# An encoder layer with routed experts: router fed from the turned residual, choices tile by tile, attention as one sequence

**Trace summary.** The page is one execution under the profiler, slowest core; times in us unless marked ns, Lnnn a source line. Parts: engine busy times, 40 slices in busy tenths (PEclk is TensorE's granted clock), DMA queues, the critical chain, the costliest instruction groups (busy, mean ns, idle before and its releaser), DMA issues.

```text
span 1537.2 us, 21381 instructions
## 1 busy us (share of the span) xinstructions
PE 1470.3 (96%) x7240; PEld 1193.3 (78%) x7240; DVE 1226.7 (80%) x1222; ACT 996.3 (65%) x828; POOL 375.7 (24%) x231
## 2 busy tenths in 40 slices
PE   5999999968999999999999999999999999999996
PEld 5887777856688888888888888888888888888885
DVE  6544554367699999999999988999999999999884
ACT  4444464144377777777777767777777777777773
POOL 1128672010022222222222222222222222222221
PEclk9999799967999999999999999999999999999998
DMA  7102002355699999999999999999999999999981
GB/s 264 55 1 110 0 1 107 123 220 200 243 372 373 373 372 376 376 372 361 368 376 373 376 378 375 363 370 377 376 375 373 365 373 367 372 366 378 381 313 22
DMA packets 89035, 450.26 MB, mean 293 GB/s; under 512 B 9024, under 2 KB 10064, under 8 KB 56240
## 3 DMA queue, kind: packets, MB, share of 16 engines
q1 hardware_dynamic: 81040, 421.85, 70.9%
q0 software_dynamic: 7392, 25.96, 7.2%
q10 hardware_dynamic: 576, 2.10, 0.3%
HBM read 433.09 MB, written 16.78 MB: 293 GB/s over the span
## 4 chain that ended last, share of the span: by engine, by line
PE 92%; DVE 4%; ACT 2%; issue 1%; DMA 0%; POOL 0%; SPq 0%; DVEq 0%; ACTq 0%; POOLq 0%
PE ps L1467 69%; PE ps L1289 6%; PE ps L1389 3%; PE ps L1342 3%; PE ps L1327 2%; PE ps L1442 1%; PE ps L1481 1%; PE ps L1449 1%; PE ps L1455 1%; PE ps L1318 1%; DVE w_lo L1138 1%; ACT probs L632 1%; PE ps L1406 1%; PE ps L1501 0%; DMA gains_in_rows<-in_ffn_norm_g 0%
## 5 line engine op out<-in xcount | busy, mean ns | idle before, releaser
L1138 DVE TENSOR_TENSOR w_lo<-w,w_hi 128x2048 fp32r<-128x2048 f32 x384 | 860.5, 2280 | 0.2
L711 ACT ACTIVATE w_hi<-w 128x2048 fp32r<-128x2048 f32 x384 | 713.8, 1907 | 99.6 <-PE ps L1467 99.6
L1467 PE MATMUL ps<-w_hi,x_hi 128*128 128x512 f32 x1024 | 292.0, 407 | 0.5 <-DVE w_lo L1138 0.5
L1467 PE MATMUL ps<-w_lo,x_hi 128*128 128x512 f32 x1024 | 277.8, 393 | 0.0
L1467 PE MATMUL ps<-w_hi,x_lo 128*128 128x512 f32 x1024 | 277.2, 393 | 0.0
L526 POOL TENSOR_TENSOR tick<-half_pow 128x1 f32<-128x1 f32 x32 | 160.6, 5017 | 446.7 <-ACT y_tok L747 446.7
L1467 PEld LDWEIGHTS ps<-w_lo,x_hi 128*128 128x128 f32 x1024 | 194.5, 190 | 42.5
L1467 PEld LDWEIGHTS ps<-w_hi,x_lo 128*128 128x128 f32 x1024 | 194.1, 190 | 42.0
L1467 PEld LDWEIGHTS ps<-w_hi,x_hi 128*128 128x128 f32 x1024 | 184.5, 191 | 47.5 <-issue 14.5
L1467 PE MATMUL ps<-w_hi,act_hi 128*128 128x512 f32 x512 | 160.9, 395 | 4.9 <-DVE act_lo L1148 4.9
L1467 PE MATMUL ps<-w_hi,act_lo 128*128 128x512 f32 x512 | 160.3, 394 | 0.0
(11 more groups left out here) (239 smaller groups left out, 1578.3 us busy)
## 6 DMA issues: line engine op xcount, KB each, us to landing
w<-in_w SPq DMA_DIRECT2D x384, 1024.0 KB, 7.6
raw<-in_w_in SPq DMA_DIRECT2D x8, 1024.0 KB, 7.3
raw<-in_w_out SPq DMA_DIRECT2D x1, 4096.0 KB, 13.7
acc<-in_x SPq DMA_DIRECT2D x4, 512.0 KB, 5.0
hf_rows<-hf ACTq DMA_DIRECT2D x4, 512.0 KB, 5.7
out<-acc SPq DMA_DIRECT2D x4, 512.0 KB, 2.6
raw<-in_w_in SPq DMA_DIRECT2D x2, 512.0 KB, 7.8
x_tok<-hf_rows,g_idx POOLq DMA_INDIRECT x34, 8.0
```

Source lines behind the costliest of these rows:

```text
L711: act.activation(w_hi[slot(i, c) % HR][:, :], ring[slot(i, c)][:, :], ACT.Copy).then_inc(hi_done, 1)
L1138: dve.tensor_tensor(w_lo_at[slot(i, c)][:, :], at_c[:, :], w_hi[slot(i, c) % HR][:, :].bitcast(F32), ALU.subtract).then_inc(lo_done, 1)
L1467: last = pe.matmul(bank(b), lhs[:, k, :], rhs[:, cols], start=(begin and j == 0 and m == 0), stop=(end and j == len(pieces) - 1 and m == 2))
```

**Timings so far.**

| what | value |
|---|---|
| median of 3 runs | 1531.15 us |
| lowest and highest | 1526.55 and 1532.32 us |
| the profiled execution's own time | 1539.32 us |
| span of its profile | 1537.2 us |
| granted TensorE clock, mean | 0.969 |
| TensorE matmul busy | 1470.3 us (96%) |
| VectorE busy | 1226.7 us (80%) |
| ScalarE busy | 996.3 us (65%) |
| GpSimd busy | 375.7 us (24%) |

**Computes.**

```python
hn = rms_norm(x, attn_norm_g); proj = hn @ w_in            # 1024 -> 2304
out_a = windowed_sink_gqa(...)      # 8 heads, +-128 tokens, ALiBi, sink logit
out_b = dilated_attention(...)      # 8 heads, branches (128,1), (512,4), (2048,16), merged
x = x + concatenate([out_a, out_b]) @ w_out
hf = rms_norm(x, ffn_norm_g)
logits = hf @ w_router + b_router                           # 32 experts
top_v, top_i = top_k(logits, 4); gates = softmax(top_v)
# every token goes to its 4 experts:
a = hf[token] @ w1[e] + b1[e]; glu, lin = a[:, :1024], a[:, 1024:]
glu = minimum(glu, 7); lin = clip(lin, -7, 7)
act = glu * sigmoid(1.702 * glu) * (lin + 1)
x = x + sum over the 4 experts of gate * (act @ w2[e] + b2[e])
```

**Change tried.** Attention: the four iterations become one unrolled sequence on TensorE, ScalarE and VectorE, whose lead of scores and exponentials runs over the border between two iterations; the staging copies go, and TensorE reads the turned queries and keys directly; group b has a bias table tile of its own; group a's tables are made for 384 columns instead of 896; the reciprocal and the two heads' normalisation are placed at three different units; and the high part of w_out is copied in pieces of 512 columns.
Router: the residual rows x1 are turned and multiplied by w_router, which has been scaled by the norm's gain, and the logits are scaled by the row's norm factor as they are read; the turns of x1 and the router products stand between the halves of the output projection; the sum of squares is taken in halves; choices and masks are made tile by tile; the token numbers of the first list are found before the gates, and the gather's indices are written at once; gates, counts and the second list come behind the first low part. The split of the expert bias rows and the first bias product stand ahead of the gather's rows. The last tile of hf is stored behind two high parts of weights on ScalarE. The loads of the two norm gains are issued by ScalarE's queue.

```diff
-    def stage(kind, it, s):
...
+    def bias_tables(kind, it, s):
+        cols = slice(256, 640) if kind == "a" else slice(0, 896)
+        if it % 2:
+            pool.wait_ge(scores_read, it * 16 + 8 * s + 8)
         for hh in range(2):
             head = it * 4 + 2 * s + hh
-            pool.tensor_scalar(table[:, s, hh, :], dist[:, :], nslope[:, head:head + 1], None, ALU.mult
...
+            to = (table if kind == "a" else table_b)[:, s, hh, cols]
+            scaled[0] += 1
+            pool.tensor_scalar(to, dist[:, cols], nslope[:, head:head + 1], None, ALU.mult).then_inc(bias_scaled, 1)
+            pool.wait_ge(bias_scaled, scaled[0])
+            pool.tensor_tensor(to, to, logs[:, 0 if kind == "a" else 1, cols], ALU.add
+                               ).then_inc(bias_ready[kind == "b"], 1)
+    scaled = [0]
     pool.wait_ge(tables_ready, 1)
     pool.wait_ge(pool_step, 3 + 2 * NP)
-    for it in range(2):
-        for s in range(2):
-            stage("a", it, s)
-    pool.wait_ge(qkt_copied[0], 7)
-    pool.wait_ge(qkt_copied[1], 6)
+    bias_tables("a", 0, 0)
+    bias_tables("a", 0, 1)
     pool.wait_ge(qkv_done, 20)
-    for it in range(2, 4):
...
+    bias_tables("b", 2, 0)
+    bias_tables("a", 1, 0)
+    bias_tables("a", 1, 1)
+    bias_tables("b", 2, 1)
+    bias_tables("b", 3, 0)
+    bias_tables("b", 3, 1)
+    for c in range(4):
+        it, j = 2 + c // 2, c % 2
+        low = it + 2 * j
+        hi = (wout_hi_last if j else w_lo)[:, it - 2, :]
+        pool.wait_ge(wout_hi_done, 4 * (c + 1))
+        pool.tensor_tensor(w_lo[:, low, :], raw[:, low, :], hi.bitcast(F32), ALU.subtract).then_inc(wout_lo_done, 1)
...
-    def attend(kind, it):
...
+    def kind_of(n):
+        return "a" if n < 32 else "b", n // 16, n % 16
+    for n in range(LEAD):
+        exp_unit(*kind_of(n))
+    for n in range(4 * 16):
+        kind, it, u = kind_of(n)
+        if n + LEAD < 4 * 16:
+            exp_unit(*kind_of(n + LEAD))
+        if u % 2 == 0:
+            copy_unit(kind, it, u)
+        if kind == "a" and u == 8:
+            sink_exp(it, 0)
+        if it in (1, 2) and u == 0:
+            sink_exp(it - 1, 1)
+        if kind == "b" and u % 2 == 1:
+            hi, loaded, _lo = wout_split(it, u // 8)
+            piece = slice((u // 2) % 4 * 512, ((u // 2) % 4 + 1) * 512)
+            act.wait_ge(wout_in, 16)
+            act.activation(hi[:, piece], loaded[:, piece], ACT.Copy).then_inc(wout_hi_done, 1)
...
+    def copy_x1(t):
         act.wait_ge(hf_turned, 2 * t + 1)
         act.activation(xt[:, 0:4, t * P:(t + 1) * P], bank(2 * t).rearrange("p (k n) -> p k n", k=4),
                        ACT.Copy).then_inc(hf_copied[0], 1)
-    square(0)
+    def store_hf(t):
+        act.wait_ge(hf_ready, t + 1)
+        act.dma_start(hf_rows[t * P:(t + 1) * P, :], hf[:, t, :]).then_inc(hf_stored, 16)
     for t in range(NT):
-        if t + 1 < NT:
...
+        square(t, 0)
+        copy_x1(t)
+        square(t, 1)
+        if t < NT - 1:
+            store_hf(t)
...
+    hi_part(0, 0)
+    hi_part(0, 1)
+    store_hf(NT - 1)
+    act.wait_ge(gap_ready, 1)
+    act.activation(top_w[:, :, :], top_w[:, :, :], ACT.Exp).then_inc(gap_exp, 1)
+    for c in range(2, HI_LEAD):
         hi_part(0, c)
...
+    dve.wait_ge(router_in, 16)
+    dve.tensor_tensor(wr[:, :, :], wr[:, :, :], gain_c[:, ND:2 * ND].unsqueeze(2).to_broadcast([P, ND, NE]),
+                      ALU.mult).then_inc(wr_scaled, 1)
+    dve.tensor_copy(tg[:, :, 0:1], tok_id[:, :].unsqueeze(2))
...
+    def softmax_part(n):
+        kind, it, u = "a" if n < 32 else "b", n // 16, n % 16
+        score_unit(kind, it, u)
+        if kind == "a" and u % UN == 7:
+            sink_gap(it, u // UN)
     dve.sem_inc(lo_done, 4)
-    dve.tensor_scalar(sinks[:, :], sinks[:, :], -1.0, None, ALU.mult).then_inc(sinks_ready, 1)
-    for it in range(4):
-        attend("a" if it < 2 else "b", it)
+    dve.tensor_scalar(own_sinks[:, :].rearrange("p (r h) -> p r h", h=2),
+                      sinks[:, :].rearrange("p (h r) -> p r h", h=2), -1.0, None, ALU.mult).then_inc(sinks_ready, 1)
+    dve.wait_ge(sinks_ready, 1)
+    for n in range(LEAD):
+        softmax_part(n)
+    for n in range(4 * 16):
+        kind, it, u = "a" if n < 32 else "b", n // 16, n % 16
+        if u % 2 == 1:
+            copy_unit(kind, it, u)
+        if n + LEAD < 4 * 16:
+            softmax_part(n + LEAD)
+        before_it, before_s = (it, 0) if u >= 8 else (it - 1, 1)
+        if before_it >= 0:
+            before_kind = "a" if before_it < 2 else "b"
+            if u % UN == 1:
+                invert(before_kind, before_it, before_s)
+            elif u % UN in (2, 4):
+                normalise(before_kind, before_it, before_s, (u % UN // 2 - 1,))
+    invert("b", 3, 1)
+    normalise("b", 3, 1, (0, 1))
...
+    def residual(t, n):
+        dve.wait_ge(out_done, 2 * t + n + 1)
+        part = acc[:, t, n * 512:(n + 1) * 512]
+        dve.tensor_tensor(part, bank(2 * t + n), part, ALU.add).then_inc(x1_done, 1)
+    def half_variance(t):
+        dve.wait_ge(sq_1, 2 * t + 1)
+        step(dve.tensor_scalar(stat[:, 4 + t:5 + t], stat[:, t:t + 1], 1.0 / D, EPS, ALU.mult, ALU.add))
+    def variance(t):
+        dve.wait_ge(sq_1, 2 * t + 2)
+        dve.scalar_tensor_tensor(out=stat[:, 4 + t:5 + t], in0=stat[:, 12 + t:13 + t], scalar=1.0 / D,
+                                 in1=stat[:, 4 + t:5 + t], op0=ALU.mult, op1=ALU.add).then_inc(var_1, 1)
+    def scale_hf(t):
         dve.wait_ge(rstd_1, t + 1)
         dve.scalar_tensor_tensor(out=hf[:, t, :], in0=acc[:, t, :], scalar=stat[:, 8 + t:9 + t],
                                  in1=gain_b[:, :], op0=ALU.mult, op1=ALU.mult).then_inc(hf_ready, 1)
-    def residual(t):
...
+    def copy_x1(t):
         dve.wait_ge(hf_turned, 2 * t + 2)
         dve.tensor_copy(xt[:, 4:8, t * P:(t + 1) * P], bank(2 * t + 1).rearrange("p (k n) -> p k n", k=4)
                         ).then_inc(hf_copied[1], 1)
-    def top_four(t):
+    def choose(t):
         dve.wait_ge(logits_done, t + 1)
-        step(dve.tensor_tensor(logits[:, t, :], bank(2 * t)[:, 0:NE], br_b[:, :], ALU.add))
+        dve.wait_ge(rstd_1, t + 1)
+        step(dve.scalar_tensor_tensor(out=logits[:, t, :], in0=bank(2 * t)[:, 0:NE], scalar=stat[:, 8 + t:9 + t],
+                                      in1=br_b[:, :], op0=ALU.mult, op1=ALU.add))
         step(dve.max(top[:, t, :], logits[:, t, :]))
-        return dve.max_index(top_i[:, t, :], top[:, t, :], logits[:, t, :])
+        step(dve.max_index(top_i[:, t, :], top[:, t, :], logits[:, t, :]))
+        step(dve.tensor_copy(top_e[:, t, :], top_i[:, t, 0:TOPK]))
+        four = chosen[:, TOPK * t:TOPK * (t + 1), :]
+        step(dve.tensor_tensor(four, slot_iota[:, 0:NE].unsqueeze(1).to_broadcast([P, TOPK, NE]),
+                               top_e[:, t, :].unsqueeze(2).to_broadcast([P, TOPK, NE]), ALU.is_equal))
+        with nc.allow_low_precision(reason="sums of one-hot rows: zeros and ones"):
+            dve.tensor_reduce(mask[:, t, :], four.rearrange("p j e -> p e j"), AX.X, ALU.add
+                              ).then_inc(mask_ready, 1)
...
     dve.wait_ge(gain_b_in, 16)
-    residual(0)
-    norm_token_tile(0)
-    for t in range(1, NT):
-        residual(t)
-        norm_token_tile(t)
-        copy_hf(t - 1)
-        if t >= 2:
-            step(top_four(t - 2))
-    copy_hf(NT - 1)
-    step(top_four(NT - 2))
-    step(top_four(NT - 1))
+    for t in range(NT):
+        residual(t, 0)
+        if t >= 1:
+            choose(t - 1)
+        half_variance(t)
+        residual(t, 1)
+        copy_x1(t)
+        variance(t)
+        if t < NT - 1:
+            scale_hf(t)
+    choose(NT - 1)
+    scale_hf(NT - 1)
     dve.tensor_tensor(top_w[:, :, :], top[:, :, 0:TOPK], top[:, :, 0:1].to_broadcast([P, NT, TOPK]),
                       ALU.subtract).then_inc(gap_ready, 1)
-    step(dve.tensor_copy(top_e[:, :, :], top_i[:, :, 0:TOPK]))
...
+    def gates():
+        dve.wait_ge(gap_exp, 1)
+        step(dve.tensor_reduce(top_s[:, :], top_w[:, :, :], AX.X, ALU.add))
+        step(dve.reciprocal(top_r[:, :], top_s[:, :]))
+        step(dve.tensor_tensor(top_w[:, :, :], top_w[:, :, :], top_r[:, :].unsqueeze(2).to_broadcast([P, NT, TOPK]),
+                               ALU.mult))
+        step(dve.tensor_tensor(weighed[:, :, :], chosen[:, :, :],
+                               top_w[:, :, :].rearrange("p t j -> p (t j)").unsqueeze(2).to_broadcast([P, 16, NE]),
+                               ALU.mult))
+        step(dve.tensor_reduce(gate_t[:, :, 0:NE], weighed[:, :, :].rearrange("p (t j) e -> p t e j", t=NT),
+                               AX.X, ALU.add))
+        dve.tensor_copy(tg[:, :, 1:2], gate_t[:, :, 0:1]).then_inc(gate_first, 1)
...
+    dve.wait_ge(ids_done, 1)
+    dve.tensor_copy(g_idx[:, 0:1], list_at(0)[:, 0:1]).then_inc(index_ready, 1)
     lo_part(0, 0)
-    dve.wait_ge(gathered, 16)
-    dve.wait_ge(list_read, 2)
```

(151 more changed lines are left out.)

218 lines of the change are left out of this document (45 added, 173 removed).

**Forecast.** TensorE was taken to bound the expert stage, which is unchanged, so the end moves with the first expert product's start. Router 8 us plus attention 9 us make 17 us off 1531, giving 1514 us, range 1503 to 1526.

**After the run.** New time over old: 0.9931, so faster.

The changed kernel takes 1521.85 us (median of 13 executions, 1517.20 to 1527.05). The kernel before took 1531.15 us beside it (13 executions, 1526.55 to 1541.22). The ratio over all executions is 0.9931, with a 95% interval of 0.9912 to 0.9950: 0.7% faster. By the medians alone it is 9.3 us, or 0.6%.

The account below looks back on a forecast made before the run.

Parts of the forecast that it names:

- 8 from the router: Between the last output product and the first expert product: the gather starts near 15 us instead of 24, gaining 8 us.
- 9 from attention: In attention: 8 us for borders and weight copies, plus 3 us for the clock, less 2 us for new waits.
- three of four tiles would be routed between the output products: Router: only one residual, one turn and copy and one router product remain after the last output product, put at 3 us.
- the indices would be there 10 us behind the last one: Router: 3 us to the logits, then 7 us for chosen tile, mask, places, first list and index, against 9 before.
- the gather would nevertheless start near 15 us: Router: the last hf tile is stored at about 6 us, a store took 8.9 us, so the gather waits for it.
- moved gates, counts and the second list: Slower case: these delay the first expert's low parts, half-clock grows 15 us, store late; about 1537 us; slower over 0.5%: 0.04.
- 8 us for borders and copies: Attention: 2 us at each of three iteration borders, and 2 us in all from copying w_out's high part in pieces.
- 2 for new waits: Attention: 2 us taken off the gain for waits that the change would add.
- 3 for the clock: Attention: 3 us for the 1.2 GHz stretch in 162 to 170, costing some 8 us, possibly gone or back elsewhere.

**Why the time fell by half of what was forecast.**

The measured gain of 9.3 us has three small causes. The largest is the move of the loads of the norm gains, about 3.8 us; the router gives 2 to 3 and attention 1 to 3. With the gain loads put back on SyncE's queue the changed kernel took 1525.65 us, 3.8 more. With the router part alone the kernel took 1528.21 us and with the attention part alone 1529.99 us, against 1531.04 of before. These three add up to 7.7 us by the medians and to 8.5 by the lowest executions (3.5, 2.2 and 2.9). But each is uncertain by 4 us, and neither the router part nor the attention part is clear of nothing by its times.

The stages say where the time went. A second profile of the kernel before, with a time of 1528.48 us, has a span 6.3 us longer than that of the changed kernel. Up to the first score the changed kernel is 5.1 us shorter, of which 4.1 are the earlier start of the projection; attention is 1.2 longer, because of the half-clock stretch told below; the output projection is 4.8 longer, the router 9.5 shorter and the first expert 2.5 longer.

The forecast was 1514 us, 17 us less: 8 from the router and 9 from attention. The time, 1521.85 us, lies inside the range of 1503 to 1526, and the direction was right. The sum was nearly twice too large.

Router, the steps that were right. It was forecast that three of four tiles would be routed between the output products, that the indices would be there 10 us behind the last one, that the gather would nevertheless start near 15 us because the store of hf lands late, and that the start of the first expert product would gain 8 us. Measured: 9.9 us, 15.1 us, and 9.4 us less from the last output product to the first expert product with the router part alone (34.2 to 24.8).

Router, the step that failed: this 8 us was entered in the sum as the gain. The turns and router products that left the tail went into the output projection, and were priced at nothing. TensorE is busy there for all of the 50.5 us, so they cost 4.8 us: the stage grew to 55.3 us, in the kernel with the router part alone as well. Another 2.3 to 2.5 us went in the first expert, where two list products of 0.6 us each now stand between weight chunks and the first chunk took 5.0 us instead of 4.0, as more of it ran at half clock. Net, 2.3 us stayed by the stages. The forecast named moved gates, counts and the second list as a danger for VectorE; with the low parts of the second and third weight chunk done ahead of the gathered rows, in VectorE's idle time, nothing changed (1522.20 us), so VectorE is not what pays.

Attention, the mis-sized term: 8 us for borders and copies, less 2 for new waits, and 3 for the clock. In the two profiled executions without a half-clock stretch there, the stage went from 111.8 to 107.2 us with the attention part alone, so 4.6 us stand against 6. The 8 us rest on a misreading. The chain of waits was read as if TensorE had turned nothing for 4.2 us at the first border between two iterations, and 2 us were taken for each of three. TensorE did turn in between, at 156.76 us, and its idle time at the three borders was 1.30, 1.12 and 1.13 us; behind the two copies of w_out it was 0.80 us each. That is 5.2 us in all, where 8 were counted. One of the new waits is named: GpSimd's table addition held a small addition of VectorE for 1.5 us at the first border, and with that table made later the stage took 105.7 us. Here the Trainium skill bears on it: the page "SBUF — State Buffer", section "SBUF: two separate sides", says that VectorE and GpSimd lock a shared pair of ports for a whole instruction, and that VectorE needs it also for operations with two SBUF inputs when GpSimd reads SBUF. The trace agrees for GpSimd's addition: the held addition ended at 155.07 us, within 0.02 us of the end of GpSimd's. It does not agree for GpSimd's multiplication of a 128x896 table by a scalar, which reads SBUF too: in the kernel before, three additions of the same 128x8 tile ran inside one (at 146.68, 152.58 and 183.64 us) and took 0.16 to 0.17 us.

Attention, the step that failed: 3 us were counted for a half-clock stretch of 162 to 170 us that "may be gone". The stretch was 20.5 us long in that profile, and the kernel before does not always have it: in the second profile, at 1528.48 us, the clock is full from 150 to 180 us, and only 8 of 30 executions, those of 1538.4 to 1540.9 us, show mean clocks as low as that of the first profile. The profiled execution, 8 us above the median, was taken for the usual one. The changed kernel does show such a stretch, 13.7 us long, in its own profile at the median time. There TensorE is busy in attention for 107.8 us, against 101.6 us in the kernel with the table made later, which has no stretch, so the clock took 6.2 us; the stage is 113.0 us long, 1.2 more than in the second profile of before. So in these profiles the clock gave nothing back, and took all of the shorter attention. That the two profiled spans differ by 17.2 us, just the forecast, is an accident of which execution was profiled.

The start, a step that was missing: the diff moved two loads of 4 KB to another queue, and the forecast gave it no term. The first product of the projection moved from 16.41 to 12.49 us, and the first score by as much, from 132.0 to 128.1. The chain of waits of before shows it as 6.59 us of waiting for a DMA; it lies outside the two stretches that were looked at.

That the time came out inside the range is in part luck: the 3.8 us of a step that was left out made up for part of what the clock and the output projection took.

What stays open: how often each kernel has the half-clock stretch in attention, and what brings it on. Which of the two, lists or clock, costs more in the first expert was not tried apart. That the gather would start earlier with a faster store of hf was not tried.

**What to carry to other kernels.**

Work that leaves a tail for a stage where the bounding engine is full is moved, not saved: price it where it lands (4.8 us here) before counting the shorter tail (9.4 us). Before a profile's slow stretch is put into a sum, compare that execution's own time with the median; this one was 8 us above it, and the stretch made its attention 8.4 us longer. A chain of waits shows one path: before a gap is read from it, look at the engine's own timeline (4.2 us on the chain, 1.30 us idle on TensorE). Read every hunk of a diff against the chain of waits from the start of the span: the smallest one here, two load issues on another queue, was worth 3.8 us of 9.3.

**What the hardware showed that was not expected.**

One kernel has several lengths that go with its granted clock. The kernel before took 1526.9 to 1529.2 us at 0.977 to 0.979, 1529.9 to 1533.6 at 0.973 to 0.977, 1538.4 to 1540.9 at 0.968 to 0.969, and the half-clock stretches lie at different places. The Trainium skill's page "TensorE: Matmul & The Clock Gate", section "What's actually happening", says that how many products at the start of one kernel run at the lower rate varies from run to run with the phase of the chip's look at TensorE's activity. The two profiles of the kernel before agree, with 6.8 and 10.2 us at half clock in the projection. They show the same further on: 20.5 us at half clock in attention in one, and none in the other.

In the changed kernel a half-clock stretch of 13.7 us followed a gap of TensorE of 1.84 us, with 8.02 us busy of 10 from 150 to 160 us. The kernel before was busy for 7.87 of 10 us there in its second profile, and the clock did not fall; nor did it with the attention part alone, behind a gap of 1.85 us. VectorE's addition on 128x8 elements took 1.68 to 1.69 us instead of 0.16 in each of four profiled kernels in which GpSimd was adding two tables of 128x896 at that moment, and ended within 0.03 us of the end of GpSimd's each time; beside GpSimd's multiplication by a scalar it took 0.16 to 0.17 us.
